# FFN and key projections on unnormalised rows, with the token factor applied to their results

**Profile.** How to read it: one execution, slowest core, us unless ns; L and a number is a source line. 1 busy time by engine, 2 the same in 40 slices (tenths; PEclk the granted TensorE clock), 3 DMA queues, 4 the chain that set the end, 5 groups by cost and what they waited for, 6 DMA issues and landing times. The chain is left out here.

```text
span 2286.5 us, 27572 instructions
## 1 busy us (share of the span) xinstructions
PE 2167.1 (95%) x10821; PEld 1584.2 (69%) x10821; DVE 1282.6 (56%) x2330; ACT 754.4 (33%) x1091; POOL 695.6 (30%) x436
## 2 busy tenths in 40 slices
PE   8859899999999999999999999999999999999898
PEld 7858688888868766778888855436875446886663
DVE  8562389984363267278882032348763574225872
ACT  3422333222243476332232131325651332332210
POOL 6614344445435500344444410011000342441000
PEclk9979899999989999999999989998999979999999
DMA  4032244434434500234443320130002213322201
GB/s 180 7 54 86 74 141 144 147 119 133 123 92 125 129 1 1 83 115 150 141 138 92 92 116 25 56 74 21 2 1 93 92 67 132 96 92 92 74 19 74
DMA packets 54096, 199.69 MB, mean 87 GB/s; under 512 B 9929, under 2 KB 10105, under 8 KB 48751
## 3 DMA queue, kind: packets, MB, share of 16 engines
q1 hardware_dynamic: 37440, 148.53, 20.7%
q0 software_dynamic: 12800, 48.23, 6.5%
q10 hardware_dynamic: 3728, 1.18, 0.3%
HBM read 179.04 MB, written 10.49 MB: 83 GB/s over the span
## 5 line engine op out<-in xcount | busy, mean ns | idle before, releaser
L1505 POOL TENSOR_TENSOR w_lo<-raw,w_hi 128x1024 fp32r<-128x1024 f32 (+1 forms) x216 | 513.8, 2379 | 854.8 <-ACT w_hi L1138 854.6
L595 PE MATMUL psum<-h_hi,w_hi 128*128 128x512 f32 x1216 | 487.6, 401 | 7.3 <-ACT h_hi L1145 5.5
L596 PE MATMUL psum<-h_hi,w_lo 128*128 128x512 f32 x1216 | 479.5, 394 | 0.0
L1138 ACT ACTIVATE w_hi<-raw 128x1024 fp32r<-128x1024 f32 (+1 forms) x216 | 224.9, 1042 | 605.8 <-PE psum L600 395.4
L600 PE MATMUL psum<-h_lo,w_hi 128*128 128x512 f32 x1216 | 303.3, 392 | 0.0
L595 PEld LDWEIGHTS psum<-h_hi,w_hi 128*128 128x128 f32 x1216 | 231.0, 190 | 71.3 <-ACT h_hi L1145 14.2
L600 PEld LDWEIGHTS psum<-h_lo,w_hi 128*128 128x128 f32 x1216 | 230.5, 190 | 48.5
L596 PEld LDWEIGHTS psum<-h_hi,w_lo 128*128 128x128 f32 x1216 | 231.9, 191 | 45.8 <-issue 0.2
L464 PE MATMUL psum<-big,ring 128*128 128x512 f32 x480 | 209.1, 594 | 0.0
L464 PEld LDWEIGHTS psum<-big,ring 128*128 128x128 f32 x480 | 90.9, 190 | 113.9 <-issue 112.6
L642 PE MATMUL psum<-f_hi,w_hi 128*128 128x512 f32 x352 | 137.6, 391 | 0.0
(11 more groups left out here) (384 smaller groups left out, 3388.2 us busy)
## 6 DMA issues: line engine op xcount, KB each, us to landing
raw<-in_ffn_w_up SPq DMA_DIRECT2D x88, 512.0 KB, 3.7
raw<-in_ffn_w_down SPq DMA_DIRECT2D x32, 512.0 KB, 3.6
raw<-in_hy_in SPq DMA_DIRECT2D x32, 512.0 KB, 3.5
ffn_buf<-in_ada_w POOLq DMA_DIRECT2D x20, 512.0 KB, 5.0
sq<-in_ada_w POOLq DMA_DIRECT2D x20, 512.0 KB, 5.1
raw<-in_ssm_w_glu SPq DMA_DIRECT2D x16, 512.0 KB, 3.7
spec<-big SPq DMA_DIRECT2D x8, 1024.0 KB, 3.9
big<-spec POOLq DMA_DIRECT2D x8, 1024.0 KB, 5.1
```

What stands on the lines that cost most here:

```text
L595: pe.matmul(o, hi[:, k, :], h_of(k), start=k == 0, stop=False)
L596: pe.matmul(o, lo[:, k, :], h_of(k), start=False, stop=False)
L1138: act.activation(w_hi[:, (n % 2) * HALF:(n % 2) * HALF + w], raw[:, (n % 4) * HALF:(n % 4) * HALF + w], ACT.Copy).then_inc(S["w_hi"], 1)
L1505: pool.tensor_tensor(w_lo[:, at:at + w], raw[:, (n % 4) * HALF:(n % 4) * HALF + w], w_hi[:, at:at + w].bitcast(F32), ALU.subtract).then_in ...
```

**Timings so far.**

- timed runs: 2296.23 us median of 3 (2291.31 to 2297.32)
- profiled execution: 2288.34 us, its span 2286.5 us
- mean granted TensorE clock: 0.963
- busy: TensorE, VectorE, ScalarE, GpSimd: 95%, 56%, 33%, 30%
- TensorE waits on h_hi (all five) and on rms (all six): 5.5 us and 10.0 us

**Reference program.**

```python
def rms_norm(x, g):
    return x * lax.rsqrt(jnp.mean(x * x, axis=-1, keepdims=True) + EPS) * g

def conv_ffn(h, w_up, conv_w, conv_b, w_down):
    gu = h @ w_up
    g, u = gu[..., :D_FF], gu[..., D_FF:]          # D_FF = 2816
    g = lax.conv_general_dilated(g, conv_w, ...) + conv_b   # causal, width 3, depthwise, along tokens
    return (jax.nn.silu(g) * u) @ w_down

def first_block(x, ...):
    for layer in range(2):
        h = rms_norm(x, norm_mix[layer])
        if layer == 0:
            x = x + s5_mixer(h, ...)               # ends in a gated projection, w_glu
        else:
            x = x + stick_breaking_attention(h, attn_w_q[0], k_shared, v_shared, attn_w_o[0])
        x = x + conv_ffn(rms_norm(x, norm_ffn[layer]), ...)
        if layer == 0:
            kv = rms_norm(x, norm_kv) @ kv_w       # k_shared, v_shared are its halves
    return rms_norm(x, norm_final)
```

**Modification.** The three norms of FFN 0, kv and FFN 1 no longer scale the rows. ScalarE writes the high part of gain times X straight from X, and VectorE the low part in one step; for seven of the eight rows this stands inside the loop of the projection before, and so do their squares. The eighth row's sum of squares and the spreading of the factor stand inside the first two tiles of the next projection. The factor R of every token is multiplied in behind the projections: on the gate tile before the convolution (the result lies in SBUF, and the convolution reads it from there), on the down tile before it is added to X, on the k and q tiles before they are split, and, as a column, on v. The up half of the FFN keeps its missing factor through the gate product until the down tile. The rounding of the gated rows moves from VectorE to ScalarE. The ada panels beside the down projection lie in another buffer and are loaded behind the third weight half of a tile instead of behind the first. Several buffers change their place.

```diff
+        ZR = scr[:, 0:2 * L].rearrange("p (k t) -> p k t", k=2)
+        DOWN_R = scr[:, 2 * L:3 * L]
+        R = rms[:, 0:L]
+        R_COL = small[:, 584:588]
...
-        ADA_ISSUE = [{2 * j: j for j in range(ADA_UP)} | {2 * FT + 3 * m: ADA_UP + m for m in range(KT)},
+        ADA_ISSUE = [{2 * j: j for j in range(ADA_UP)} | {2 * FT + 3 * m + 2: ADA_UP + m for m in range(KT)},
...
-                Hb[:, (j % 2) * HALF:(j % 2 + 1) * HALF]
+                ffn_buf[:, (j % 2) * HALF:(j % 2 + 1) * HALF]
...
+            def sums(name, ks):
+
+                o = take(pe, ("norm", name)) if ks[0] == 0 else ps(("norm", name))
+                for k in ks:
+                    pe.wait_ge(S["sq_ready"], n_sq[0] + 1)
+                    n_sq[0] += 1
+                    for j in range(4):
+                        i = pe.matmul(o[32 * j:32 * j + 32, 0:P], mat("ones")[:, 0:32],
+                                      sq_of(name, k)[:, j * P:(j + 1) * P], start=k == 0, stop=k == KT - 1,
+                                      skip_group_check=True)
+                    if name == "kv" and k < KT - 1:
+                        i.then_inc(S["sq_used"], 1)
+                if ks[-1] == KT - 1:
+                    fills(i, ("norm", name))
+
+            def factor(name):
+                def mid(t):
+                    if t == 0:
+                        sums(name, (KT - 1,))
+                    if t == 1:
+                        if name == "kv":
+                            o = take(pe, ("rc", name))
+                            pe.wait_ge(S["rn_ready"], WIDE_NORMS.index(name) + 1)
+                            fills(pe.transpose(o[:, 0:P], rows_of(name), mat("ident")), ("rc", name))
+                        spread(name)
+                return mid
...
                         pe.matmul(o, hi[:, k, :], h_of(k), start=k == 0, stop=False)
                         pe.matmul(o, lo[:, k, :], h_of(k), start=False, stop=False)
+                    if mid:
+                        mid(t)
                     for k in range(KT):
                         if t == 0:
                             lo_wait(k)
@@ -624,11 +666,12 @@
...
-                norm(f"ffn{l}")
+                sums(f"ffn{l}", range(KT - 1))
                 def beside(t):
                     if t % 2 and 1 <= t // 2 <= ADA_UP:
                         ada_turn(ADA_UP1 * l + t // 2 - 1)
-                lin_split(lambda t: (f"up{l}", t), A[f"ffn_w_up{l}"], 2 * FT, h_hi_wait(f"ffn{l}"), h_lo_wait(f"ffn{l}"), beside)
+                lin_split(lambda t: (f"up{l}", t), A[f"ffn_w_up{l}"], 2 * FT, h_hi_wait(f"ffn{l}"), h_lo_wait(f"ffn{l}"), beside,
+                          h=H_PARTS[f"ffn{l}"], mid=factor(f"ffn{l}"))
...
-                                pe.wait_ge(S["gated"], FT * l + kk + 1)
+                                pe.wait_ge(S["lo_done"], FT * l + kk + 1)
                             pe.matmul(o, hi[:, k, :], FHI[:, kk, :], start=kk == 0, stop=False)
...
                         ada_turn(j)
+                    if l == 0 and m == 4:
+                        sums("kv", range(4))
 
             ffn(0)
-            norm("kv")
-            lin_split(lambda t: ("k", t), A["kv_k"], 8, h_hi_wait("kv"), h_lo_wait("kv"))
+            sums("kv", range(4, KT - 1))
+            lin_split(lambda t: ("k", t), A["kv_k"], 8, h_hi_wait("kv"), h_lo_wait("kv"), h=H_PARTS["kv"],
+                      mid=factor("kv"))
...
+            def gained(name, k):
+                act.activation(H_PARTS[name][0][:, k, :], X[:, k, :], ACT.Copy, scale=col(name, k)).then_inc(S["h_hi"], 1)
+
+            def row(name, k):
+                x_wait(k)
+                gained(name, k)
+                if name == "kv" and k >= 4:
+                    act.wait_ge(S["sq_used"], n_used[0] + k - 3)
+                act.activation(sq_of(name, k), X[:, k, :], ACT.Square).then_inc(S["sq_ready"], 1)
+
+            def root(name):
+                act.preload_act_table_set("sqrt_and_others")
+                act.wait_ge(*full(("norm", name)))
+                frees(act.activation(rows_of(name), ps(("norm", name))[:, 0:P], ACT.Sqrt, bias=eps, scale=1.0 / D),
+                      ("norm", name))
+                n_x[0] += 8
+                n_used[0] += 7 * (name == "kv")
...
             for m in range(8):
-                for n in (2 * m + 2, 2 * m + 3):
-                    split_hi(n)
+                split_hi(2 * m + 2)
+                if m < 7:
+                    split_hi(2 * m + 3)
                 if m >= 2:
                     act.wait_ge(*free(("glu", 2 * (m - 2))))
                 evac(("glu", 2 * m + 1), scr[:, (m % 2) * L:(m % 2 + 1) * L], func=ACT.Sigmoid)
+                if m == 7:
+                    split_hi(2 * m + 3)
+                if m:
+                    row("ffn0", m - 1)
+            row("ffn0", 7)
...
                 n0 = HALVES_AT[f"ffn{l}"]
-                norm(f"ffn{l}", ready=x_wait, then=n0 if l else None)
-                n_x[0] += 8
-                split_rows(f"ffn{l}")
+                root(f"ffn{l}")
 
                 def silu(m):
-                    act.wait_ge(*free((f"up{l}", 2 * m)))
+                    act.wait_ge(S["conv_done"], FT * l + m + 1)
                     if m >= 2:
-                        act.wait_ge(S["gated"], FT * l + m - 1)
+                        act.wait_ge(S["lo_done"], FT * l + m - 1)
                     act.activation(SILU[:, m % 2, :], CONVG[:, m % 2, :], ACT.Silu).then_inc(S["silu_ready"], 1)
+
+                def gate_hi(m):
+                    act.wait_ge(*free((f"up{l}", 2 * m + 1)))
+                    act.activation(FHI[:, m, :], SILU[:, m % 2, :], ACT.Copy).then_inc(S["gate_hi"], 1)
 
                 for m in range(FT):
                     if m >= 2:
                         act.wait_ge(S["silu_ready"], FT * l + m - 1)
-                    act.wait_ge(*full((f"up{l}", 2 * m)))
-                    act.activation(CONVG[:, m % 2, :], ps((f"up{l}", 2 * m)), ACT.Identity,
+                    act.wait_ge(*free((f"up{l}", 2 * m)))
+                    act.activation(CONVG[:, m % 2, :], ZR[:, m % 2, :], ACT.Identity,
                                    bias=col(f"conv{l}", 3 * FT + m), scale=col(f"conv{l}", 2 * FT + m)) \
                         .then_inc(S["conv_base"], 1)
                     split_hi(n0 + 2 * m + 2)
+                    if m >= 2:
+                        gate_hi(m - 2)
                     if m >= 1:
                         silu(m - 1)
                     split_hi(n0 + 2 * m + 3)
+                gate_hi(FT - 2)
                 silu(FT - 1)
+                gate_hi(FT - 1)
                 for n in range(n0 + 2 * FT + 2, n0 + HALVES):
                     split_hi(n)
+                    m = (n - n0 - 2 * FT) // 3
+                    if l == 0 and (n - n0 - 2 * FT) % 3 == 2 and m:
+                        row("kv", m - 1)
 
             ffn(0)
-            norm("kv", ready=x_wait, then=HALVES_AT["k"])
-            split_rows("kv")
+            split_hi(HALVES_AT["k"])
+            row("kv", 7)
+            split_hi(HALVES_AT["k"] + 1)
+            root("kv")
             for t in range(8):
-                key = ("k", t)
                 split_hi(HALVES_AT["k"] + t + 2)
-                split_rows("mix1", (t,), QHI)
-                act.wait_ge(*full(key))
+                gained("mix1", t)
+                act.wait_ge(*free(("k", t)))
                 for h in (2 * t, 2 * t + 1):
-                    act.activation(KS[half(h), h, :], ps(key)[half(h), :], ACT.Copy).then_inc(S["ks_hi"], 1)
+                    act.activation(KS[half(h), h, :], KQ[t % 2][half(h), :], ACT.Copy).then_inc(S["ks_hi"], 1)
...
             weights(HEADS - 1, 1)
             for t in range(6):
                 split_hi(HALVES_AT["wo"] + t + 2)
-            n_x[0] += 8
+                if t:
+                    row("ffn1", t - 1)
+            split_hi(HALVES_AT["ffn1"])
+            row("ffn1", 5)
+            row("ffn1", 6)
+            split_hi(HALVES_AT["ffn1"] + 1)
+            row("ffn1", 7)
             ffn(1)
...
                 if j == ADA_UP:
-                    pool.wait_ge(*full(("up0", 2 * FT - 1)))
+                    pool.wait_ge(S["lo_done"], FT)
                 pool.dma_start(ada_weights(j), A[f"ada_w{j // 24}"][j % 24][:, :].rearrange("p (k n) -> p k n", k=KT)) \
                     .then_inc(S[f"ada_in{j % 2}"], 16)
...
+            def rest(name, k):
+                hi, lo = H_PARTS[name]
+                dve.wait_ge(S["h_hi"], SPLIT_AT[name] + k + 1)
+                STT(lo[:, k, :], X[:, k, :], col(name, k), hi[:, k, :].bitcast(F32), ALU.mult, ALU.subtract) \
+                    .then_inc(S["h_lo"], 1)
+
             for m in range(8):
...
+            def add_x(name, gatecol=None, beside=None, factor=None, then=None):
                 for m in range(8):
                     if beside:
                         beside(m)
                     key = (name, m)
                     dve.wait_ge(*full(key))
```

(142 more changed lines are left out.)

73 lines of the change are left out of this document (27 added, 46 removed).

**Estimate beforehand.** TensorE was taken to bound all stages the change touches. 43 us returned at three starts less 10 of stalls leaves -33; plus 24 (FFN 0), 4 (FFN 1) and 20 (down projection) gives +15: 2309 us, range 2275 to 2333.

**After the run.** Slower: a run takes 4.4% more time than it did.

The changed kernel takes 2394.6 us (median of 4 runs, 2392.0 to 2400.9) against 2293.8 us of the kernel before: 1.044 times as long, 95% interval 1.041 to 1.047. It is slower by about 101 us, and 62 us beyond the end of the range.

The account below looks back on a forecast made before the run.

Parts of the forecast that it names:

- Slower, not faster: Whole kernel: 15 us slower, 2309 us; chances slower 0.58, same 0.17, faster 0.25.
- 43 us of gain at the starts of FFN 0, kv and FFN 1: Three starts: each then needs only the first tile and about 2 us of sums, returning 13 to 16 us each.
- 10 us of it lost again because the factor R is late: Both FFNs: conv base waits for the product with R, third tile's weight split behind it; about 5 us stall each.
- 48 us of further work and waits: Added time: 24 us in FFN 0's rounds, 4 us in FFN 1, 20 us of waits in the down projection.
- A start of 7.4 us: Each of the three starts: first tile's 24 matmuls, 5.4 us, and about 2 us of sums.
- the case without losses: Strongest other side: VectorE's rounds fit beside two tiles, loads land in time, about 33 us saved, 2264 us; faster 0.25.
- More work of VectorE beside up projection 0: FFN 0: VectorE works nearly without pause; 0.5 to 1.9 us more per round, about 24 us over 20.
- The ada load behind the third weight half: Down projection: late load's sums end behind the tile; TensorE waits eight times, 1.7 to 3.9 us each, 20 us.
- SBUF steps against GpSimd: FFN 0: conv steps now read SBUF alone; such steps stood still during GpSimd's subtraction, those from PSUM held 0.75 us.
- FFN 1, 5 us at its start and 4 us beside its rounds: FFN 1: about 5 us stall because R is late, and 4 us added by VectorE's further work.

Follow-up runs that it names:

- all three edits: Changed kernel with rounding ahead of the conv base, ada loads behind the first weight half, conv steps on PSUM: 2265.7 us, 0.989 of the kernel before.
- the run above: Changed kernel with the product with R written back to PSUM, where conv base and both conv steps read it: 2371.1 us, 1.035 of the kernel before.

**Why the prediction had the direction and missed the size.**

**The main cause.** In the changed kernel ScalarE rounds the weights two tiles ahead behind the conv base (its own step of the convolution), and the conv base now waits for VectorE's product of the tile with R. That closes a circle through four engines in every round of two up tiles of FFN 0: product, conv base, rounding, GpSimd's subtraction, tile, product. The subtraction takes 2.4 us by itself, but VectorE's chain of 14 products for the ada sums held it up by 2.9 us more, and TensorE then waited some 2.5 us in every round with such a chain. Two tiles are 11.2 us of TensorE's work; a round took 13.8 to 13.9 us at first and 15.2 to 15.5 us later. With the rounding put ahead of the conv base alone, TensorE's wait on the low weights went from 57.5 us to 1.3 us, the round to 11.16 us, and the kernel from 2394.6 to 2316.8 us. That is 78 of the 129 us that lie between the changed kernel and the one in which, besides, the ada loads were moved back and the conv steps read PSUM again (2265.7 us). The order alone does not cost this: in FFN 1 of the changed kernel it is the same, the subtraction took 2.4 us, and behind the third tile TensorE waited in no round.

**Slower, not faster: right.** The forecast was +15 us: 43 us of gain at the starts of FFN 0, kv and FFN 1, 10 us of it lost again because the factor R is late, and 48 us of further work and waits. The gain was there: the starts fell from 24.4, 20.9 and 20.3 us to 9.4, 9.7 and 7.4 us, 39 us in all. (A start of 7.4 us, as forecast, would give 17.0, 13.5 and 12.9 us, not 13 to 16 each; the sum of 43 is right. The forecast of 2309 us is 15 above 2294, but 2264 is 33 below 2297.) With all three edits the kernel took 2265.7 us, 25 us below the kernel before; the text had named 2264 us for the case without losses. That the two agree is partly luck: the 10 us of stalls that 2264 still held were down to one wait of 0.6 us, while the first tile of the down projection still waited 3.7 us for its ada sums and the second block took 7 us longer than before.

**More work of VectorE beside up projection 0, 0.5 to 1.9 us a round, 24 us in all: wrong, the step that failed.** The prediction counted VectorE's steps, longer where GpSimd's subtractions hold them up, as a load that overflows the round. It does not: with the rounding moved they fill 11.16 of 11.20 us and TensorE waits only once, 1.3 us. From the second to the twentieth round FFN 0 took 268.6 us instead of 200.7, and 201.7 with the rounding moved. What was missed is latency. The prediction saw that the rounding stands behind the product with R, and charged it once for each FFN, 5 us at the start, where R is late; it then let the later rounds go free, as if the product always came at once and the subtraction always took 2.4 us. It also had VectorE stand still for GpSimd, as in the kernel before; in the rounds of FFN 0 it was GpSimd that stood. The circle adds up: 0.7 us for the product, 0.8 for the base, 1.05 for the rounding and 2.4 for the subtraction are about 5 us, which the other tile of the round (5.5 us) hides; with 2.9 us of waiting for the ada chain they are about 8 us, and TensorE's wait of 2.48 us is the difference. The 5 us could have been added up ahead of the run; the 2.9 us could not be read from the kernel before, where the subtraction asked within the same chain and took 2.40 us.

**TensorE's clock: left out.** A round of 15.47 us is 11.16 us of work and 2.48 of waiting; the other 1.8 us come from matmuls behind the wait at a granted clock of 0.50, from 427.7 to 430.9: they start 0.43 us apart instead of 0.226, and the granted clock of the round is 0.88. Not every wait brought this: in the first five rounds the same wait left the clock at 1.00 and the round at 13.9 us, and with the conv steps on PSUM a wait of 1.84 us left it at 1.00 in 13 rounds (13.2 us) and lowered it to 0.88 in five (14.8 us). The late sums of the down projection brought the same: 0.89 over its tiles, where the kernel before had 1.00.

**The ada load behind the third weight half, 20 us: right in kind, too small by half.** The waits were forecast at 1.7 to 3.9 us each (its own terms, 635.4 + 5.1 + 2.8 to 4 less 641.59, give 1.7 to 2.9); they were 4.4 us on average and up to 5.7, 35.2 in all. The landing was right (5.1 us); the sums were not: in the longest of the waits 1.5 and 5.8 us for a panel of two vectors instead of 2.8 to 4, since two subtractions of GpSimd (2.39 and 2.38 us, asking at 645.35 and 649.41) fell into them. The low clock behind each wait adds some 2.4 us: a tile took 22.0 us instead of 15.2, which is 4.4 of waiting and the rest. With the load put back alone the seven tiles went from 153.9 to 110.7 us and the kernel from 2394.6 to 2354.9 us.

**SBUF steps against GpSimd: right, and a side cause of the loss.** The prediction had steps on SBUF alone stand still while GpSimd subtracts, and read it from the cast's mean of 1.44 us, which by itself shows no standing still. Single steps in the timeline of the kernel before do:

```profile
296.91 0.50 DVE L1915 CAST f_hi<-ffn_buf 128x512 fp32r<-128x512 f32 x1
405.62 0.75 DVE L1926 SCALAR_TENSOR_TENSOR ffn_buf<-psum,cols,ffn_buf 128x510 f32<-128x510 f32 x1
405.83 2.41 POOL L1505 TENSOR_TENSOR w_lo<-raw,w_hi 128x1024 fp32r<-128x1024 f32 x1 [3.96 <-ACT w_hi L1138]
407.03 1.50 DVE L1915 CAST f_hi<-ffn_buf 128x512 fp32r<-128x512 f32 x1
```

The cast at 296.91 came between two subtractions, of which one ended at 296.69 and the other began at 299.14, and took 0.50 us. The cast at 407.03 began within a subtraction, took 1.50 us and ended 0.3 us behind it; 19 of the 20 casts took 1.48 to 1.50 us. The conv step from PSUM at 405.62 lay beside that subtraction for 0.54 us and took its 0.75 us all the same. The conv steps of the changed kernel agree: the second, on SBUF, takes 2.7 us when a subtraction holds it up, and 0.75 us when it reads PSUM, at 442.83 in the run above, within the last 2.4 us of GpSimd's call. That GpSimd may be the one that stands was not in the prediction. And the length of the conv steps was a side cause: with the conv steps back on PSUM and nothing else changed the kernel still took 2371.1 us.

**FFN 1, 5 us at its start and 4 us beside its rounds: near in the sum, by two errors.** The stretch from the output projection to the first down tile gained 3.7 us net, and 11.6 us with the rounding moved, so the rounding behind the late R cost 7.9 us there instead of 5: TensorE waited 4.1 us once, for the third tile, and had a granted clock of 0.82 in the 16 us behind it. The rounds cost little: 11.6 of the 12.9 us gained at the start were left. The ada panels there carry one vector instead of two.

**Left open.** Why the ada chain held up GpSimd in FFN 0 and not in the kernel before was not tried, and no run took that waiting away by itself with ScalarE's order left as in the change; that the order costs nothing without it rests on the sum of the circle and on FFN 1. The second block, which the change does not touch, took 951.1 us before and 956.3 to 959.0 us in the changed kernel and all its variants, one profiled execution each. Part of it is one stretch of the filter stage, 52.0 us at a granted clock of 0.97 before and 56.8 us at 0.85 after; why the clock is lower there was not tried.

**What to carry to other kernels.**

Before a wait is put ahead of work in an engine's program, list what stands behind it there. If that is the preparation of the next tile, add up the chain from the new wait to the tile, with room for a step that another engine can hold up (here the subtraction, by 2.9 us), and set it against the time that hides it, in every round and not only in the first; put the preparation ahead of the wait. Price the waits of TensorE with the lower clock that can follow them, here up to 1.8 us a round. When a load is moved later, add to its landing the sums behind it at the length that they have beside the other engines' work (here 7.2 us, from 646.56 to 653.77, where 2.8 to 4 were reckoned).

**What the hardware showed that was not expected.**

Of GpSimd's subtraction and VectorE's short steps on SBUF, either was at times the one that waited. In FFN 0 of the changed kernel the subtraction, asking at 436.19, 1.3 us into a chain of 14 steps that start 0.26 us apart, was passed by nine more steps and by the first conv step; it ended 5.32 us later, which leaves 2.9 us of waiting beside its own 2.4 us. In the kernel before it asked in the same chain, 0.7 us after its start, and in 19 of 20 rounds had its turn within one step: it took 2.40 us in the round shown, and the chain 5.90 us instead of 3.75. The first four tiles of down projection 0 in the changed kernel show both, with eight steps of the chain still to come each time: 2.38 us twice and 4.5 us twice.

So ten steps of VectorE in a row passed a subtraction that had asked; what decides it stays open. In the run with the rounding ahead of the conv base the first subtraction of the round asked before the chain began and took 2.40 us, while VectorE's first ada products stood (1.96 us for the two instead of 0.47); the second asked within the chain and took 3.83 us, and TensorE waited for neither.
